# New orders at four seams of a hybrid encoder layer on one core: weight halves, first scores, first cross product, gate products

### Which function is being tuned?

```python
h = rms_norm(x, norm_gain) * (1 + scale[:, None]) + shift[:, None]
qa, ka, va, ga, qr, kr, vr, gr = split(h @ w_in)
na = neighborhood_attention(norm(qa), norm(ka), va, na_rpb) * silu(ga)
fwd = retention_chunkwise(rot(qr), rot(kr), vr, lg_f, strict=False)
bwd = flip(retention_chunkwise(flip(qr), flip(kr), flip(vr), lg_b, strict=True))
ret = rms_norm(fwd + bwd, ret_out_gain) * silu(gr)
y = x + gate[:, None] * (concat([na, ret]) @ w_out)
```

### What does the change do?

Four groups of edits. In retention's first pair the reductions and the norms stand ahead of the weight halves that were among them, and the sums `f_y` and `f_c` (`add_y`, `add_c22`) ahead of the low half of A22; at the seam of the passes the same sums stand ahead of the low halves of A11 and S4. Retention's last turns and products (`finish_heads`) come after attention's first scores, and the copy of its last part (`finish_part`) after the first exponential. The first cross product of the output stage moves into the last attention unit, with its total, squares and norm. On GpSimd `gate_and_rstd` is split into `gate_up` (two products that need the tile's loads) and `raise_stat` (the power), and the order becomes: the gate products of tile t+1, then the power of tile t. The diff, cut to its core:

```diff
 # retention, scalar
-                    if not late:
-                        before.take(act, PAIRS - 1, 0)
-                    f.copy_x(act, g + RET0)
+                    f.copy_x(act, g + RET0)
...
+                        before.take(act, PAIRS - 1, 0)
                         before.take(act, PAIRS - 1, 1)
 # retention, vector
-                        make_lo(S3)
                         decay_k(g - 1, before_p)
+                        make_lo(S3)
                         make_lo(S2)
...
                         f.add_c21(dve, RET0 - 1, 1)
+                        before.reduce(dve, PAIRS - 1, 0)
+                        before.reduce(dve, PAIRS - 1, 1)
                         make_lo(S3)
-                        before.reduce(dve, PAIRS - 1, 0)
+                        before.norm(dve, PAIRS - 1, 1, 0)
                         make_lo(S2)
-                        before.reduce(dve, PAIRS - 1, 1)
-                        before.norm(dve, PAIRS - 1, 1, 0)
+                        before.norm(dve, PAIRS - 1, 1, 1)
                         make_lo(A12)
-                        before.norm(dve, PAIRS - 1, 1, 1)
-                        make_lo(A22)
-                        before.low(dve, PAIRS - 1, 0)
-                    if ends_pass:
-                        w.make_lo(dve, 3, A11)
                     f.add_y(dve, g + RET0)
...
                     f.add_c22(dve, g + RET0, par)
                     if ends_pass:
-                        w.make_lo(dve, 3, S4)
+                        w.make_lo(dve, 3, A11)
+                    if new:
+                        w.make_lo(dve, 2 + p, A22)
+                    if not late:
+                        before.low(dve, PAIRS - 1, 0)
                     f.add_c12(dve, g + RET0, par)
-                    if late:
-                        make_lo(A22)
-                    else:
+                    if not late:
                         before.low(dve, PAIRS - 1, 1)
                     f.add_c11(dve, g + RET0, par, False)
                     if ends_pass:
+                        w.make_lo(dve, 3, S4)
+                    f.add_c21(dve, g + RET0, par)
+                    if ends_pass:
                         w.make_lo(dve, 3, S1)
-                    f.add_c21(dve, g + RET0, par)
 # attention, scalar
-        for j in range(GH):
+        exponentiate(0, 0, False)
+        retention.finish_part(act)
+        for j in range(1, GH):
             exponentiate(0, j, False)
...
-                body(b0 + INNER + 1, True, False, units=UNITS - 1)
+                body(b0 + INNER + 1, True, False, units=UNITS - 2)
+        o.raise_rates(act)
+        unit(BODIES - 1, UNITS - 2, True, True)
         o.make_decay(act)
...
+        o.square(act, 0)
         w_out.make_hi(act, KB - 1)
-        o.square(act, 0)
 # attention, vector
         o.begin(dve)
+        unit(BODIES - 1, slot, slot, UNITS - 2, True, True)
         take_out(BODIES - 1, STEPS - GH + 1, True)
+        o.total_up(dve, 0, 0, 0)
+        take_out(BODIES - 1, STEPS - GH + 3, True)
+        o.norm(dve, 0, 0)
+        scale_unit(BODIES - 1, UNITS - 2)
         dve.wait_ge(o.decay_made, 1)
         o.carry(dve, 0, 0, 0)
-        take_out(BODIES - 1, STEPS - GH + 3, True)
+        o.mix_up(dve, 0, 0)
         w_out.make_lo(dve, KB - 1)
-        o.total_up(dve, 0, 0, 0)
-        scale_unit(BODIES - 1, UNITS - 2)
-        o.norm(dve, 0, 0)
-        o.mix_up(dve, 0, 0)
         scale_unit(BODIES - 1, UNITS - 1)
 # attention, tensor
-            if not last:
+            if last:
+                pe.wait_ge(biased_made, STEPS * BODIES)
+                o.cross(pe, 0, 0, 0)
+            else:
                 score(b, u + 1, next_edge)
...
         score(0, 0, False)
+        retention.finish_heads(pe)
 # output stage, gpsimd
+        o.gate_up(pool, 0, 0)
+
         def body(i, last):
             for par in range(2):
-                o.gate_and_rstd(pool, 2 * i + par, par, i)
+                if not (last and par == 1):
+                    o.gate_up(pool, 1 - par, i + par)
+                o.raise_stat(pool, 2 * i + par)
```

More of the change, by code:

```diff
@@ L1405, in _, with take_part @@
             wait_apart(pool, filled, 48 * QR * len(FILLS))
+        def take_part(act, g):
+            act.wait_ge(part_done, g + 1)
+            at_least(act, part_stored, 16 * g)
+            nc.scalar.activation(part[:], so_bank[:], ACT.Copy).then_inc(part_made, 1)
         @block.scalar
@@ L1429, in take_kv @@
                 nc.scalar.activation(kv_out[:], kv_bank[:], ACT.Copy).then_inc(kv_out_made, 1)
[L1431 to L1434, removed]
             def body(b, p):
@@ L1471, in body @@
                             act.wait_ge(before.stored, K_STORES * PAIRS)
-                        take_part(g - 1)
+                        take_part(act, g - 1)
                     else:
+                        before.take(act, PAIRS - 1, 0)
                         before.take(act, PAIRS - 1, 1)
@@ L1483, in _ @@
             take_kv(LAST_PAIR)
-            take_part(LAST_PAIR)
         @block.vector
@@ L1619, in _, with turn_heads, scores @@
             weigh(LAST_PAIR, RET_PASSES - 1)
+        def turn_heads(pe, g, a):
+            pe.wait_ge(rotated, 4 * g + 2 * a + 2)
+            at_least(pe, turned_out, 2 * g + a - 1)
+            for n in range(4):
+                last = nc.tensor.transpose(qk_banks[a][:, n, :], rot[:, a, n * RHD:(n + 1) * RHD], ident[:])
+            last.then_inc(qk_turned, 1)
+        def scores(pe, g):
+            pe.wait_ge(turned_out, 2 * g + 2)
+            at_least(pe, part_made, g)
+            for n in range(4):
+                cols = slice(n * C, (n + 1) * C)
+                last = nc.tensor.matmul(so_bank[:, cols], turned[:, 1, cols], turned[:, 0, cols],
+                                        start=True, stop=True)
+            last.then_inc(scored, 1)
@@ new lines, in key_values @@
+        def key_values(pe, g, par, a, done):
+            pe.wait_ge(k_decayed, g + 1)
+            if a == 1:
+                at_least(pe, kv_out_made, g)
+            else:
+                pe.wait_ge(state_made, 2 * g + 3)
+            for n in range(4):
+                cols = slice(n * RHD, (n + 1) * RHD)
+                last = nc.tensor.matmul(kv_bank[:, cols], k_dec[:, a, cols], c[par][:, n // 2, n % 2, 2],
+                                        start=True, stop=True)
+            last.then_inc(done, 1)
@@ new lines, in outputs @@
+        def outputs(pe, g, par):
+            pe.wait_ge(weighted_made, g + 1)
+            pe.wait_ge(q_decayed, 2 * g + 2)
+            pe.wait_ge(state_made, 2 * g + 2)
+            for n in range(4):
+                t, h = n // 2, n % 2
+                cols = slice(n * C, (n + 1) * C)
+                nc.tensor.matmul(so_bank[:, cols], weighted[:, cols], c[par][:, t, h, 2], start=True, stop=False)
+                last = nc.tensor.matmul(so_bank[:, cols], q_dec[:, 1, cols], state[:, 2 * par + 1 - t, h],
+                                        start=False, stop=True)
+            last.then_inc(part_done, 1)
@@ L1621, in _ @@
         @block.tensor
         def _(pe):
[L1624 to L1662, removed]
@@ L1681, in body @@
                             pe.wait_ge(before.gate_made, 2)
-                        turn_heads(g - 1, 0)
-                        turn_heads(g - 1, 1)
-                        key_values(g - 1, 1 - par, 1, kv_b_done)
+                        turn_heads(pe, g - 1, 0)
+                        turn_heads(pe, g - 1, 1)
+                        key_values(pe, g - 1, 1 - par, 1, kv_b_done)
                     multiply(S3)
                     if late:
-                        scores(g - 1)
-                        key_values(g - 1, 1 - par, 0, kv_f_done)
+                        scores(pe, g - 1)
+                        key_values(pe, g - 1, 1 - par, 0, kv_f_done)
                     multiply(S2)
                     if late:
-                        outputs(g - 1, 1 - par)
+                        outputs(pe, g - 1, 1 - par)
                     else:
@@ L1699, in _, with finish_heads, finish_part @@
             over_passes(pe, body)
[L1700 to L1705, removed]
+        def finish_heads(pe):
+            turn_heads(pe, LAST_PAIR, 0)
+            turn_heads(pe, LAST_PAIR, 1)
+            key_values(pe, LAST_PAIR, 1, 1, kv_b_done)
+            scores(pe, LAST_PAIR)
+            key_values(pe, LAST_PAIR, 1, 0, kv_f_done)
+            outputs(pe, LAST_PAIR, 1)
+        def finish_part(act):
+            take_part(act, LAST_PAIR)
         return RetentionEnd(f.copied, f.added, turned_out, kv_out_made, part_made, state_made,
-                            (kv_stored, part_stored, qf_stored, gate_stored))
+                            (kv_stored, part_stored, qf_stored, gate_stored), finish_heads, finish_part)
 class Strips:
@@ L1779, in load_first @@
         sp.dma_start(table[:, rest:], self.tables_d[0][:, rest:]).then_inc(self.tables_in[0], 16)
```

(28 more changed lines are left out.)

### Where does the old version spend its time?

One profiled execution on the slowest core, in us unless ns is written; L12 is line 12 of the kernel. 1 busy time (PEld: TensorE's weight loads), 2 busy tenths in 40 slices (PEclk: granted clock), 3 DMA queues, 4 the chain that ended last, 5 costly groups with the idle time before them and its releaser, 6 DMA issues.

```text
span 2845.4 us, 48667 instructions
## 1 busy us (share of the span) xinstructions
PE 2746.3 (97%) x15656; PEld 2311.9 (81%) x15656; DVE 1788.4 (63%) x3536; ACT 980.3 (34%) x2008; POOL 848.2 (30%) x947
## 2 busy tenths in 40 slices
PE   5999999999999999999999999989999889999999
PEld 2777877888887888888888888878888678888887
DVE  6777876565556455555644555557777667777765
ACT  4556564222224111111311111137887751111110
POOL 1234333676674232300000000013343333333331
PEclk7999999999999999999999999999999999999999
DMA  8899998899887888865765566678899755556563
GB/s 323 319 366 352 356 360 311 296 324 319 303 289 279 287 275 286 264 203 197 288 205 196 196 204 199 203 241 250 255 306 273 234 189 199 206 200 211 194 208 132
DMA packets 269302, 732.34 MB, mean 257 GB/s; under 512 B 33077, under 2 KB 100661, under 8 KB 263131
## 3 DMA queue, kind: packets, MB, share of 16 engines
q1 hardware_dynamic: 232571, 626.22, 64.8%
q0 software_dynamic: 36608, 104.57, 11.2%
HBM read 503.44 MB, written 235.04 MB: 260 GB/s over the span
## 4 chain that ended last, share of the span: by engine, by line
PE 48%; issue 1%; ACT 1%; DVE 1%; DMA 1%; POOL 0%; ACTq 0%; DVEq 0%; SPq 0%
PE proj L429 13%; PE t_bank L2384 8%; PE t_bank L2105 4%; PE o_bank L2122 4%; PE s_bank L2384 4%; PE o_bank L2384 4%; PE s_bank L2095 4%; PE extra L1648 1%; PE s_bank L2374 1%; PE s_bank L2366 1%; PE extra L1660 1%; PE extra L1636 1%; PE extra L1659 1%; DMA part_d<-r_part 1%; PE extra L1628 1%
## 5 line engine op out<-in xcount | busy, mean ns | idle before, releaser
L429 PE MATMUL proj<-w_hi,h 128*128 128x512 f32 x4160 | 1339.1, 395 | 34.3 <-DVE f_c L445 14.6
L429 PEld LDWEIGHTS proj<-w_hi,h 128*128 128x128 f32 x4160 | 787.1, 189 | 204.2 <-issue 27.2
L429 PE MATMUL proj<-w_lo,h 128*128 128x512 f32 x2080 | 814.8, 392 | 0.0
L429 PEld LDWEIGHTS proj<-w_lo,h 128*128 128x128 f32 x2080 | 393.8, 189 | 75.9
L1901 POOL CAST q_block<-q_strip 128x512 fp32r<-128x512 f32 x80 | 52.5, 656 | 919.5 <-DMA q_strip<-q_d 671.8
L1939 ACT ACTIVATE probs<-biased,neg_max 128x360 f32<-128x360 f32 (+3 forms) x320 | 218.0, 683 | 74.3 <-DVE neg_max L2005 74.0
L2290 ACT ACTIVATE o_m_hi<-s_bank 128x512 fp32r<-128x512 f32 x80 | 43.4, 595 | 420.7 <-PE s_bank L2374 420.7
L445 DVE TENSOR_TENSOR f_y<-proj,f_x 128x512 f32<-128x512 f32 x80 | 55.1, 689 | 185.2 <-ACT f_x L442 185.2
L2005 DVE CUSTOM_DVE_ANT_0 biased<-s_bank,bias_table 128x360 f32<-128x360 f32 (+3 forms) x320 | 165.0, 553 | 3.1 <-PE s_bank L2095 2.9
L2105 PE MATMUL t_bank<-ident,probs 128*120 128x128 f32 (+2 forms) x1056 | 147.7, 278 | 9.3 <-DVE probs_T L2014 3.8
L550 ACT ACTIVATE a_h_full<-a_h_full,one_seq 128x128 f32<-128x128 f32 x320 | 127.5, 482 | 61.6 <-DVE a_h_full L541 57.3
(11 more groups left out here) (172 smaller groups left out, 5007.0 us busy)
## 6 DMA issues: line engine op xcount, KB each, us to landing
h<-h_d SPq DMA_DIRECT2D x406, 512.0 KB, 4.6
h_d<-h SPq DMA_DIRECT2D x140, 512.0 KB, 4.6
k_strip<-kT_d SPq DMA_DIRECT2D x12, 1920.0 KB, 14.1
a_x<-in_x SPq DMA_DIRECT2D x20, 1024.0 KB, 7.5
a_xT<-in_xT SPq DMA_DIRECT2D x20, 1024.0 KB, 10.0
kT_d<-k_k_parts POOLq DMA_DIRECT2D x80, 256.0 KB, 6.7
q_strip<-q_d SPq DMA_DIRECT2D x40, 512.0 KB, 7.1
o_x<-in_x SPq DMA_DIRECT2D x40, 512.0 KB, 4.4
```

The lines of the kernel that those rows point to most:

```text
L429: last = self.nc.tensor.matmul(bank, h[:, side, k, :], w_side[:, k, :], start=(BEGINS[j] and k == 0 and n == 0), stop=(k == 3 and n == 2), ...
```

### How long did it take before?

| | |
|---|---|
| median of 3 runs | 2850.9 us (2847.85 to 2851.44) |
| profiled execution: its own time, its span | 2847.24 us, 2845.4 us |
| busy: TensorE, VectorE, ScalarE, GpSimd | 2746.3, 1788.4, 980.3, 848.2 us |
| TensorE's waits at the first retention pair (880 to 930 us) | 5.8 us for `f_y`, 1.0 us for `f_c` |
| at the seam of the passes (1370 to 1420 us) | 1.7 us for `r_k_dec`, 1.0 us for `f_y` |
| at attention's start (1880 to 1900 us) | 4.8 us for `r_rot` in two waits, 2.1 us for `probs`, 0.2 us for `r_k_dec` |
| at the output stage's start (2295 to 2330 us) | 4.5 us for `o_mix`, 1.7 us for `na_out_T` |
| TensorE's waits from 2440 to 2840 us | none in the view of waits |

### What happened to the run time?

The kernel now needs 7.2% more time.

The changed kernel took 3052.15 us (median of four runs, 3048.12 to 3067.46) against 2849.38 us before in four runs: a ratio of 1.0716, 95% interval 1.0694 to 1.0738. The profiled execution took 3048.12 us, with a span of 3046.3 us.

A forecast was written before the change was run, and what follows sets the result against it. TensorE, busy for 97% of the span, was taken to bound the kernel before; about 37 output tiles x 6 us = 222 us lost, less some 6 us of seams, gave a stated 3062 us, range 3000 to 3100.

The forecast's parts named there:

- The ring: Output stage: power and mixing wait for the next tile's loads, which wait for mixing; about 19.6 us a tile, 18.5 overlapped.
- The case that the prediction gave against itself: Output stage: next tile's loads have landed whenever GpSimd reaches them, nothing lost, 2845 us; faster by over 0.2%: chance 0.07.
- Its size: Output stage: links sum to about 19.6 us, 18.5 overlapped, against a 12.92 us period; 37 x 6 = 222 us lost.
- mixing's end to the store: Output tile: from the end of mixing, through scaling and adding, to the store of y; 2.3 us.
- store to the attention rows' loads: Output tile, DMA queue: from the store to the issue of the next attention loads; 4.4 us.
- loads to products: Output tile: from the issue of the attention rows' loads to GpSimd's gate products; 7.55 us.
- The two products: Output tile: GpSimd's gate products, which power and mixing wait for; 3.2 us.
- TensorE's wait: Output stage: TensorE must wait some 6 us a tile, as buffers hold only two tiles; about 37 tiles.
- The seams: Better orders at three seams and an earlier first cross product, shortening a 4.5 us wait; together about 6 us at most gained.
- The first retention pair: Retention: stops waiting 5.8 us for one sum, but its S3 weight half now follows the reductions; 1 to 2 us gained.
- pass seam: Seam between the passes: better order, but it keeps its VectorE chain; under 1 us gained.
- Attention's start: Start of attention: scores and first exponential move ahead of the last part's copy; about 2 us gained.

### Why was the prediction right?

The main cause of the measured time is one reordering on GpSimd: the gate products of tile t+1 were put ahead of the power of tile t. With that order alone put back in the changed kernel it took 2847.66 us, a ratio of 1.0004 to the kernel before (0.9981 to 1.0026); with the new order alone brought into the kernel before it took 3050.33 us. The changed kernel took 3052.15 us.

*The ring.* The prediction said that power and mixing would wait for the next tile's loads, and that those loads in turn would wait for mixing, over scaling, adding and the store on one DMA queue. The trace after shows each link in that order: one round, from gate products to gate products, took 18.35 us (2562.86 to 2581.21 us), and the chain of waits shows no TensorE in it. The step from one tile's turn to the next one's was 12.92 us before and 18.18 us after. Two runs took the ring apart. With mixing moved behind scaling and adding in the changed kernel the step fell to 14.36 us (2904.76 us in all). With two thirds of the projection's matmuls left out it stayed at 18.07 us. The case that the prediction gave against itself, loads that have landed whenever GpSimd reaches them, did not come: GpSimd's first product waited 562.1 us in all for the attention rows. GpSimd held the power although its operand was ready: in one tile of the trace the mean was ready at 2574.11 us and the power started at 2583.70 us, behind the products of the next tile. The Trainium skill, page "TensorE: Matmul & The Clock Gate", section "Architectural detail: the array is 16× 32×32, not 1× 128×128", says that GpSimd is strictly first in, first out on each of its cores (Q7); the trace agrees, with these 9.6 us. Whether a third buffer would break the ring too was not tried.

*Its size.* The prediction summed 19.6 us, or 18.5 us where starts overlap, and took about 19 us: 37 tiles by 6 us. Measured were 18.18 us, 37 by 5.26 us. Terms, predicted and measured in one tile of the trace: mixing's end to the store 2.3 and 2.17 us, store to the attention rows' loads 4.4 and 3.84, loads to products 7.55 and 7.54, products 3.2 and 2.5, power with the step to mixing 1.0 and 1.2, mixing 1.1 and 1.1. Two terms were too large. The two products took 3.3 us in the mean of the stage before, beside a busy VectorE; in the ring VectorE waits meanwhile, and they take 2.6 us in the mean. The issues between the store and the attention rows' loads took 3.84 us where they had taken 4.4 us before. What made either shorter was not tried apart. That the whole came closer (211 us forecast, 203 measured) than its parts is in part luck: the 37 steps were put 27 us too high (222 against 194.7), while the first and the last step of the stage, which the sum left out, cost 6.1 and 2.3 us more than before, and of the seams' 6 us only 2.3 are seen ahead of the first tile's turn. The prediction's own sum, 2851 + 222 - 6, gives 3067 us and not the 3062 that it states.

*TensorE's wait.* The prediction put it at some 6 us a tile. The view of waits shows 106.5 us in 32 waits, 3.3 us each. The other 2 us are in longer matmuls: after its 4.09 us of idle time the turn of the tile took 1.97 us, where it took 1.03 us before the change, and TensorE was busy for 568.32 us in the stage against 492.00 us before with the same work. So it ran at 1.2 GHz for a part of each tile: in this one the granted clock was 0.50 from the turn's start at 2567.70 to 2572.50 us and 1.00 from then to 2583 us (0.87 over the stage, 1.00 before). It cost nothing by itself: with two thirds of the matmuls left out the granted clock was 0.69 and the step the same.

*The seams.* The prediction expected some 6 us back from the other edits. With GpSimd's order put back they gave together nothing that could be told apart from no change: the interval, 0.9981 to 1.0026, runs from 5.4 us less to 7.4 us more, so that 6 us lie just outside it and a few us do not. The first retention pair gained at first what was expected, 1 to 2 us: from the last but one key turn to the first retention turn it took 44.60 us before and 42.85 us after. The wait of 5.8 us for a sum went down to 0.6 us, and a wait of 3.9 us came up where the low half of S3 now follows the reductions (made from 900.45 to 902.73 us, the matmuls resume at 902.83). But to the second pair's first turn it took 73.76 us before and 73.61 us after: in between TensorE waited 3.21 us for decayed keys (2.83 before) and then ran at a granted clock of 0.53 for 6.5 us (0.68 for 5.3 us before). With GpSimd's old order and the same seam edits that clock was 1.00 and the stretch took 71.04 us, so against the one trace of before these two put the pair's gain at 0.2 and at 2.7 us. At the pass seam TensorE's waits were 3.2 us in all before and 2.5 us after.

Attention's start gave nothing, where 2 us were expected: from the last projection matmul to the first turn it took 17.37 us before and 17.50 us after. The scores had moved ahead, but waited 5.0 us, to 1887.30 us, for a release that the profile gives to the first bias table's load (issued at 1872.66 us, landed 14.6 us later); before the change that load had landed at about 1886 us, while retention's last turns ran, and the scores started only at 1894.70 us. That step, that the scores were free to start, failed. At the output stage's start, with GpSimd's old order, the wait ahead of the first tile's turn was 3.7 us against 4.5 us before. The edits at the pass seam and around the first cross product were not run apart from the others.

### What carries over to other kernels?

On an engine that works in program order, an instruction for the next tile that waits for a load must not stand ahead of one that the present tile needs, unless that load has surely landed: here 1.01 us of power, held behind it, cost 5.26 us in each tile. Before such a reordering, follow the load backwards: if its issue depends, over buffers or over a shared queue, on the result that is now held up, there is a ring, and its length is the sum of the links and not the longest of them. To find what sets a period, make one suspect much shorter: with TensorE's busy time in the stage cut from 568 to 303 us the step was still 18.07 us, and one move on another engine took 3.8 us off it.

### What did the runs show of the hardware?

In the output stage a wait in each tile cost TensorE its clock in one kernel and not in another. In the changed kernel, with 4.09 us of idle time ahead of the turn, the stage's granted clock was 0.87; with mixing moved behind the adding, 1.06 us ahead of the turn, it was 1.00. Of its two levels, 2.4 and 1.2 GHz, the turn ran at the lower in the first case (1.97 us) and near the upper in the second (1.09 us). The Trainium skill, page "TensorE: Matmul & The Clock Gate", section "HAM oscillation — how this bites in real kernels", describes a kernel in which a wait for loads in every tile has this effect in every tile; the trace agrees for the longer wait, but here the lower clock did not lengthen the step. The length of one wait does not settle it: at the first retention pair a wait of 3.21 us in the changed kernel was followed by a granted clock of 0.53, and one of 3.69 us, with GpSimd's old order put back, by 1.00.

Where GpSimd and VectorE worked side by side, both took longer. Before the change VectorE's four updates of the state (128x128 each) took 3.21 us from 2508.91 us, beside the gate products of 1.89 and 1.34 us; in the ring, with GpSimd standing, the same four took 1.13 us (from 2569.50 us). In the mean of the stage one update took 0.74 us before and 0.35 us after, and the two gate products 3.3 and 2.6 us. No run tried the overlap apart from the rest.

The issue of the DMAs was a large link: from the store at 2569.83 us to the end of the last attention rows' issue (2573.67 + 2.79) 6.6 of the 18.35 us passed, in which SyncE issued one DMA after the other.
